# Mix product of an encoder block from high and low parts instead of plain fp32 matmuls

### Which function is being tuned?

```python
x = x + 0.5 * swiglu(rmsnorm(x, norm_ffn1), ffn1_w_in, ffn1_w_out)
h = rmsnorm(x, norm_mix)
q_r, k_r, v_r, g_r, q_a, k_a, v_a, gate_r, gate_a = split(h @ w_in)
y_ret = retention_branch(q_r, k_r, v_r, g_r, ..., w_ret_out)   # group norm, silu(g_r) gate, @ w_ret_out
y_att = window_attention_branch(q_a, k_a, v_a, sink, w_att_out)
merged = sigmoid(gate_r) * y_ret + sigmoid(gate_a) * y_att     # 1024 wide
x = x + merged @ w_out                                         # the mix product: 1024 x 1024 weights
x = x + 0.5 * swiglu(rmsnorm(x, norm_ffn2), ffn2_w_in, ffn2_w_out)   # 1024 -> 2 x 2752 -> 1024
y = rmsnorm(x, norm_final)
```

### What does the change do?

The four mix tiles are split like the others, and the merged heads too: ScalarE writes their high part (`m_hi`), VectorE the low part (`m_lo`), and each of the 16 fp32 products becomes the three fp32r matmuls of `three`. The splitting of tiles 23 and 24 stands right behind that of tile 20, ahead of the silu of `g` on ScalarE and ahead of the mean of `y` on VectorE; tiles 25 and 26 follow after the last sigmoid. The mix tiles now take units for their high parts. `three`, `whole_product` and `unit_plan` are as shown above. The order in which tiles are loaded, and what each load waits for, are not edited.

```diff
--- before.py
+++ after.py
@@ -100,7 +100,7 @@
 GROUPS = [part for step in GROUPS for part in ([step + ".0"] * (step in HALVED) + [step])]
 
 
-WHOLE = [t for t, name in enumerate(TILES) if name.partition(".")[0] in ("ret", "mix")]
+WHOLE = [t for t, name in enumerate(TILES) if name.partition(".")[0] == "ret"]
 
 
 def splits_before(t):
@@ -350,7 +350,7 @@
         sig_r, sig_a = (chunks(high_plain, c, 1) for c in (2, 3))
         q_t = at("q_t", [P, RH, P], F32, offset=AT_X + 30 * KB)[:, :, :]
         ret_p = dmat[:, :, :]
-        m_t = chunks(high_plain, 0, 1)
+        m_hi, m_lo = chunks(high_cols, 0, 1), chunks(low_cols, 0, 1)
         merged = at("merged", [P, KT, P], F32, offset=AT_REST)
         y_t = chunks(low_plain, 7, 1)[:, 0:RH, :]
         x2 = chunks(low_plain, 7, 1)
@@ -500,8 +500,8 @@
             return a.rearrange("p (g f d) -> p g f d", g=g, f=2)
 
 
-        COPIES = ["ka", "qa", "k", "q", "y", "m0", "m1"]
-        SPLIT = ["att", "x0", "x1"] + [f"h{g}" for g in range(FG + 1)]
+        COPIES = ["ka", "qa", "k", "q", "y"]
+        SPLIT = ["att", "m0", "m1", "x0", "x1"] + [f"h{g}" for g in range(FG + 1)]
 
         def copy_of(name):
             return COPIES.index(name) + 1
@@ -1281,18 +1281,18 @@
                     wait_tile(t)
                     for kk in range(2):
                         k = 2 * j + kk
-                        mm = whole_product(ps[:, i, :], m_t[:, k, :], t, D * kk + HALF * i, HALF, k == 0, k == KT - 1)
+                        mm = three(ps[:, i, :], (m_hi[:, k, :], m_lo[:, k, :]), t, D * kk + HALF * i, HALF, k == 0, k == KT - 1)
                     half_done(f"mix{i}", j, mm)
                 return mm
 
             turn_merged(0)
             begin("ret1")
             retained(7, 1, range(2, 4)).then_inc(group_done, 1)
-            pe.wait_ge(copied, copy_of("m0"))
+            pe.wait_ge(low_done, parts_of("m0"))
             mix(0, range(2))
             turn_merged(1)
             mix(1, range(1))
-            pe.wait_ge(copied, copy_of("m1"))
+            pe.wait_ge(low_done, parts_of("m1"))
             begin("mix0")
             mix(0, range(2, 4)).then_inc(group_done, 1)
             mix(1, range(1, 2))
@@ -1818,6 +1818,8 @@
             tile_high(18)
             tile_high(19)
             tile_high(20)
+            for t in range(23, 25):
+                tile_high(t)
             act.wait_ge(group_done, ended("g"))
             act.activation(g_tok[:, :], ps[:, bank_of("g"), :], ACT.Silu, scale=rinv_own).then_inc(g_silu, 1)
             root_ahead()
@@ -1836,12 +1838,14 @@
             act.wait_ge(group_done, ended("turn_y"))
             act.activation(y_t, heads(ps[:, 3, :]), ACT.Copy).then_inc(copied, 1)
             sigmoid(3)
+            tile_high(25)
+            act.wait_ge(group_done, ended("turn_m0"))
+            act.activation(m_hi[:, 0:4, :], heads(ps[:, 2, :]), ACT.Copy).then_inc(high_done, 1)
+            tile_high(26)
+            act.wait_ge(group_done, ended("turn_m1"))
+            act.activation(m_hi[:, 4:8, :], heads(ps[:, 3, :]), ACT.Copy).then_inc(high_done, 1)
             tile_high(27)
-            act.wait_ge(group_done, ended("turn_m0"))
-            act.activation(m_t[:, 0:4, :], heads(ps[:, 2, :]), ACT.Copy).then_inc(copied, 1)
             tile_high(28)
-            act.wait_ge(group_done, ended("turn_m1"))
-            act.activation(m_t[:, 4:8, :], heads(ps[:, 3, :]), ACT.Copy).then_inc(copied, 1)
             tile_high(29)
 
 
@@ -2453,6 +2457,8 @@
             tile_low(19)
             add_state(7)
             tile_low(20)
+            for t in range(23, 25):
+                tile_low(t)
 
 
             dve.wait_ge(y_scaled, RH)
@@ -2508,9 +2514,18 @@
                                                    op1=ALU.subtract)
                 low.then_inc(low_done, 1)
 
+            def low_merged(i):
+                dve.wait_ge(high_done, parts_of(f"m{i}"))
+                dve.tensor_tensor(m_lo[:, 4 * i:4 * i + 4, :], heads(ps[:, 2 + i, :]), f32(m_hi[:, 4 * i:4 * i + 4, :]), ALU.subtract
+                                  ).then_inc(low_done, 1)
+
             merge(0)
+            tile_low(25)
+            low_merged(0)
             gate_attention(1)
             merge(1)
+            tile_low(26)
+            low_merged(1)
             tile_low(27)
             add_mixed(0)
             tile_low(28)
```

### What did one profiled run look like?

One profiled execution on the slowest core, in us unless ns is written; L12 is line 12 of the kernel. 1 busy time (PEld: TensorE's weight loads), 2 busy tenths in 40 slices (PEclk: granted clock), 3 DMA queues, 4 the chain that ended last, 5 costly groups with the idle time before them and its releaser, 6 DMA issues.

```text
span 929.7 us, 10807 instructions; the slowest of 8 cores (924.7 to 929.7 us)
## 1 busy us (share of the span) xinstructions
PE 908.9 (98%) x4095; PEld 742.6 (80%) x4095; DVE 654.3 (70%) x753; ACT 446.4 (48%) x543; POOL 324.4 (35%) x235
## 2 busy tenths in 40 slices
PE   6998999999999999999999999999999999999997
PEld 4886888888888888887788888888888878758886
DVE  5998576666657566676877667749875548459986
ACT  5872332333333233336464646546633435449574
POOL 0033443443444425366787777780000000000000
PEclk9999999999999999999999999999999999999999
DMA  8625432324323333439843634415713355999993
GB/s 263 217 69 169 145 104 74 120 79 137 102 91 102 105 111 104 156 103 294 287 155 113 226 114 166 128 34 171 239 69 136 110 190 178 329 315 313 318 304 114
DMA packets 74835, 152.37 MB, mean 164 GB/s; under 512 B 5408, under 2 KB 37408, under 8 KB 69920
## 3 DMA queue, kind: packets, MB, share of 16 engines
q1 hardware_dynamic: 62464, 138.87, 46.1%
q10 hardware_dynamic: 12320, 12.81, 4.4%
HBM read 130.95 MB, written 20.71 MB: 163 GB/s over the span
## 4 chain that ended last, share of the span: by engine, by line
PE 49%; POOL 2%; ACT 1%; DVE 1%; issue 0%; ACTq 0%
PE ps L1023 25%; PE ps L866 19%; PE ps L1032 2%; POOL lo L2685 1%; PE ps L1049 1%; PE ps L1098 1%; ACT hi L1498 0%; PE ps L1106 0%; PE ps L1181 0%; DVE rstd L2099 0%; DVE t_lo L2041 0%; PE ps L843 0%; DVE x L2077 0%; ACT tq_hi L1561 0%; POOL t_lo L2667 0%
## 5 line engine op out<-in xcount | busy, mean ns | idle before, releaser
L2077 DVE SCALAR_TENSOR_TENSOR x<-ps,x 128x512 f32<-128x512 f32 x140 | 94.6, 687 | 54.3 <-PE ps L866 53.1
L1023 PE MATMUL ps<-wt_part,a_hi 128*128 128x512 f32 (+1 forms) x392 | 117.5, 380 | 0.0
L2622 POOL TENSOR_TENSOR gb<-gb,rstd 128x512 f32<-128x512 f32 x20 | 43.7, 2183 | 126.6 <-DVE gb L2005 126.6
L1023 PEld LDWEIGHTS ps<-wt_part,a_hi 128*128 128x128 f32 x392 | 71.1, 188 | 13.8 <-issue 1.1
L1927 DVE TENSOR_TENSOR wt_part<-wt_raw,wt_part 128x2048 fp32r<-128x2048 f32 (+1 forms) x33 | 73.8, 2251 | 5.1 <-ACT wt_part L1403 5.0
L1023 PE MATMUL ps<-wt_part,a_lo 128*128 128x512 f32 (+1 forms) x200 | 75.4, 377 | 0.0
L866 PE MATMUL ps<-t_hi,hi 128*128 128x512 f32 x176 | 69.0, 392 | 3.3 <-DVE t_lo L2041 2.3
L866 PE MATMUL ps<-t_lo,hi 128*128 128x512 f32 x176 | 68.5, 389 | 0.0
L866 PE MATMUL ps<-t_hi,lo 128*128 128x512 f32 x176 | 68.5, 389 | 0.0
L1403 ACT ACTIVATE wt_part<-wt_raw 128x2048 fp32r<-128x2048 f32 (+1 forms) x33 | 61.7, 1887 | 12.8 <-DMA wt_raw<-w 9.8
L866 PE MATMUL ps<-t_hi,hi_b 128*128 128x512 f32 x160 | 63.0, 394 | 2.7 <-DVE gb L2005 1.9
(11 more groups left out here) (373 smaller groups left out, 2278.0 us busy)
## 6 DMA issues: line engine op xcount, KB each, us to landing
wt_raw<-w SPq DMA_DIRECT2D x38, 1024.0 KB, 9.2
b_spill<-diff SPq DMA_DIRECT2D x41, 256.0 KB, 4.5
st_a<-win SPq DMA_DIRECT2D x20, 512.0 KB, 3.7
st_b<-win SPq DMA_DIRECT2D x20, 512.0 KB, 4.6
t_lo<-b_spill SPq DMA_DIRECT2D x20, 512.0 KB, 8.4
low_plain<-w SPq DMA_DIRECT2D x10, 1024.0 KB, 7.7
high_plain<-w SPq DMA_DIRECT2D x9, 1024.0 KB, 14.8
b_spill<-rawv SPq DMA_DIRECT2D x33, 256.0 KB, 4.7
```

What stands on the lines that cost most here:

```text
L1023: mm = pe.matmul(to if units[b] < SOLID_UNITS or n < HALF else two(to), left[a], columns(units[b], start, n)[rows], start=first and part = ...
L2077: dve.scalar_tensor_tensor(out=x[:, m, part], in0=ps[:, bank, :], scalar=0.5, in1=x[:, m, part], op0=ALU.mult, op1=ALU.add).then_inc(xacc, 1)
L2622: pool.tensor_tensor(gb[:, R], gb[:, R], rstd[:, R], ALU.mult).then_inc(g2_scaled, 1)
```

### How long did it take before?

| | |
|---|---|
| time, median of 3 runs (lowest to highest) | 931.37 us (931.19 to 932.76) |
| time of the profiled execution | 931.53 us |
| span of the profiled core, slowest of 8 (others) | 929.7 us (924.7 to 928.0) |
| TensorE matmul busy | 908.9 us, 98% |
| VectorE busy | 654.3 us, 70% |
| ScalarE busy | 446.4 us, 48% |
| GpSimd busy | 324.4 us, 35% |
| from HBM / to HBM | 130.95 MB / 20.71 MB, 163 GB/s over the span |
| DMA, 780 to 900 us | 0.91 to 1.05 busy, 298 to 348 GB/s by stage |
| DMA, 900 to 929.7 us | 0.52 busy, 146 GB/s |
| granted TensorE clock, 780 to 900 us | 1.00 |

### What was predicted before the run?

TensorE was taken to bound the kernel from 780 us on, with DMA nearly saturated. Stall +9.5, shorter product -2.7, VectorE work +1.0, hidden work -0.4: 931.4 + 7.4 = 938.8 us, range 935.0 to 942.0.

### Faster or slower?

The edit cost 1.2% of the run time.

The changed kernel takes 943.33 us (median of 4 runs, 942.89 to 943.78) against 931.82 us for the kernel before on the same chip: 11.5 us slower, a ratio of 1.0116 with a 95% interval of 1.0099 to 1.0133. The profiled execution took 943.78 us; its slowest core is core 7 with a span of 942.0 us (the others 934.3 to 941.8). In some executions one die runs at a lower granted clock and takes longer; every time and ratio here is of the executions without that.

The account below looks back on a forecast made before the run.

Parts of the forecast that it names:

- VectorE's work in between: Before the mix product's second half: VectorE's low part of the merged heads and tile splits give back about 1 us.
- the 0.4 us set against it: Taken off the sum for work on VectorE and ScalarE that the stall before gate3 hides: 0.4 us.
- way to the other side: Tiles 23 and 24 land before ScalarE needs them; no stall, shorter mix product only: 928.7 us; chance of faster 0.04.

### Why the prediction had the direction and not the size

The forecast was 7.4 us slower (938.8 us, range 935.0 to 942.0); 11.5 us slower were measured (943.33 us), outside the range. Two steps failed. The clock of TensorE behind its stall was put at nothing and cost 2.6 us, and the load stream was held to lose less than TensorE and not to set the end, where it lost more and cost another 1.6 us.

**The main cause of the slowdown, a load that ScalarE waits for ahead of the silu of g, was named.** The prediction read that the mix tiles 23 and 24 land at 797.8 and 801.0 us, that ScalarE works in program order, and that TensorE can't start gate3 without the silu. The change has just that: ScalarE takes the silu at 804.80 us, not 794.54, and TensorE stands idle for 10.3 us on the slowest core, 8.6 to 10.3 on all eight and 9.2 on their mean, where 9.5 was forecast. On the slowest core the stall was 0.8 us longer than forecast, most of it because tile 24 landed at 801.6 us and not at 801.0. With the two splits moved behind the silu the kernel took the time of the kernel before (ratio 1.000, 0.998 to 1.002); with the wait alone put into the kernel before it was 0.78% slower. That shows the wait for the load as the main cause, and not the units, the product or the splitting as a whole. Of the splitting, one piece belongs to the stall: the copy of tile 24 (1.91 us) stands between its landing and the silu, and the table load (1.28 us) comes only behind it. With the wait alone, without these two, TensorE stood 5.1 to 7.6 us.

**The clock behind the stall was left out of the sum.** The prediction counted the idle time and let TensorE go on at full clock. The granted clock averaged 0.56 from 806 to 812 us of the slowest core, which is mostly the lower of its two levels, 1.2 in place of 2.4 GHz, after TensorE had been idle for 10.3 us; the first half of gate3 took 5.49 us and not 2.91. That is 2.6 us on this core, 2.0 us on the mean of the eight (4.90 us against 2.91). With the stall filled with extra matmuls until 0.9 to 1.8 us of idle time were left, the same 12 matmuls took 3.01 to 3.06 us, and the granted clock stood at 1.00 (read on one of these cores). The Trainium skill (TensorE: Matmul & The Clock Gate, "Wait — 56ns, not 53.3ns?") has matmuls of 512 columns start 426.7 ns apart at the lower clock. The trace agrees: three of them span 1.28 us behind the stall, 0.427 us each. At full clock this kernel's are 0.227 us apart.

**"The DMA stream loses less than that, as it has about 8 us of loads queued there, so it does not set the end" failed.** The queue did hold loads to about 806 us, but the next load waits for TensorE to be done with the unit it goes to, and TensorE was 12.7 us late after stall and slow clock together, so that the load issued at 798.3 us before went out at 811.1. From 806 to 812 us the DMA share was 0.01, and from 780 to 840 us it averaged 0.78 (0.78 to 0.82 on the eight cores) where it was 0.99 before: on this core the stream lost 60 x (0.99 - 0.78) = 12.6 us of its work, an estimate from these shares, and not less than the 9.5 us of the forecast stall. TensorE itself, with the shorter product, was 10.7 us late by the first silu of the second feed-forward block (853.50 us against 842.85). Behind the gap the stream runs full, 310 to 330 GB/s from 840 us on, and can't catch up; before, the last tile came just about in time. From the first silu of the second feed-forward block to the last square the slowest core took 83.6 us where the slowest core before took 82.0, and one core 86.7. On that slowest core this is 1.6 us.

**The product's gain was sized about right.** 16 products by 0.86 - 0.69 us, less 1 us for VectorE's work in between, gave 1.7 us, 2.1 with the 0.4 us set against it. Only what is left over of these terms was measured, not each. Between g's silu and the first silu of the second feed-forward block the change with its stall filled took 46.1 us on the cores at full clock, before 48.3 us: 2.2 us; without the stall it is 2.0 us. The Trainium skill (FP8 and Floating Point Precision, "TensorE Precision Notes") says that true fp32 takes four passes through the array. The trace agrees: an fp32 product of 512 columns takes 0.86 us, 3.8 times the 0.227 us of one fp32r matmul.

On the slowest cores before and after, the terms are 10.3 (stall) + 2.6 (clock) - 2.2 (product) + 1.6 (late loads) = 12.3 us, against 942.0 - 929.7 = 12.3 us of span. The forecast had 9.5 - 2.1 = 7.4: of the 4.9 us between, 2.6 are the clock, 1.6 the loads, and 0.8 the longer stall of the slowest core, less 0.1 of the product. These are the two profiled executions (931.53 and 943.78 us), which lie a little further apart than the medians, 11.5 us.

The prediction's way to the other side, no stall and 2.7 us gained, did not come even where the stall was taken away. There the product's 2.0 us were lost to the last loads: with the last 20 of the 60 tiles (40 to 59) halved in bytes, the version without the stall was 0.22% faster than the kernel before with the same loads halved; with full loads it was the same. How much of the wait for the last loads was there in the kernel before is bounded by its own halved run, 0.1% (0.9987, 0.9977 to 0.9998). Why the stretch of the version without the stall up to the last square takes 85 to 87 us and not 84, which the 82 of before and the 2 us that TensorE gained would give, is explained only in part; the two traces are from different chips. From 780 to 840 us the cores without the stall moved 307 to 319 GB/s (mean 314) and those of the kernel before 315 to 321 (mean 318), by an estimate 0.8 us of loads. On the chip of the halved runs both kernels moved 320 in that stretch, so the lower rate is not shown to come from the change. The rest stays open.

### What carries over to other kernels?

An instruction that waits for a load is only as cheap as the load is early: before work that needs a weight tile is put ahead of something on the critical path, on an engine that goes in program order, read that tile's landing time and not just the engine's idle time. Price a stall of TensorE as the idle time, plus the matmuls behind it at the lower clock, plus what the load stream loses when the buffers come free later: loads queued ahead delay that loss, and here did not reduce it. And where the last loads arrive just in time, a shorter product gives nothing until the loads give way too.

### What did the runs show of the hardware?

- TensorE idle for 5.1 to 10.3 us had the next 12 matmuls at 4.43 to 5.49 us in place of 2.91, on all 24 cores of the three runs with such a stall (the change, the wait alone, and one tile ahead of the silu). The cost did not grow with the length of the idle time: 5.49 us behind 5.6, 6.2, 7.6 and 10.3 us, but 4.51 behind 9.2 us. With 2.1 to 2.7 us left behind 34 extra matmuls they took 4.61 on three cores; with 0.9 to 1.8 us left, 3.01 to 3.06 on five.
- Ahead of the silu the table load took 1.28 us, and the silu started 0.01 us behind it.
- A DMA stream of 300 to 323 GB/s fell to 4 GB/s for 6 us since its next load waited for TensorE to free a buffer: it went out at 811.06 us, 0.03 us after the end of the matmuls that it waited for.
